# A recurrent mixer's low-rank products as 64x64 quarters at the end of the unit before

### What does this kernel compute?

```python
w_log = -softplus(-(w0 + einsum('btr,drc->dbtc', tanh(wd), w_up))) - 0.5
decay = exp(-exp(w_log))
a = sigmoid(a0 + einsum('btr,drc->dbtc', ad, a_up))
...
def step(s, inp):
    w, kk, a, k, v, r = inp
    sa = einsum('dbhij,dbhj->dbhi', s, kk)
    s = s * w[..., None, :] - sa[..., :, None] * (kk * a)[..., None, :] + v[..., :, None] * k[..., None, :]
    return s, einsum('dbhij,dbhj->dbhi', s, r)
```

### What does the change do?

The products of unit i+2 are made in slots 33 and 35 of iteration i, 512 tokens in the first and 256 in the second. Each of decay and rate is split into two quarters of 64 rows by 64 columns, and the decay goes to bank 7, the rate to bank 3. A slot has four quarters and two tanh. The sums on VectorE move from slots 2, 3, 4 to 0, 1, 2, and the exponentials on ScalarE from slots 7, 8, 9 to 3, 6, 9. The first Gram product into bank 3 waits for the tanh that reads it, and the first quarters of a unit wait for the last copy out of bank 3. Ahead of the loop the products of unit 0 stand closer together. Hunks that only rename the returned tuple are left out.

```diff
         norm = (i + 2) // 2 if i % 2 == EVEN and (i + 2) // 2 < DC else None
         tile = i // 2 if i % 2 == EVEN and 0 <= i < UNITS else None
         final = (i - MERGE) // 2 if i % 2 == ODD and i >= MERGE else None
-        return build, scan, prep, norm, tile, final
+        factors = i + 2 if i + 2 < UNITS else None
+        return build, scan, prep, norm, tile, final, factors
 
     ITERATIONS = range(-1, UNITS + 2)
     SLOTS_ = 36
     TURNED_AT = {13: (0, 8), 16: (8, NCH)}
+    FACTORS_AT = (33, 35)
     scan_order = ((0, 1, 2), (0, 2, 1))
 
     def solve_step(k):
...
                     pe.wait_ge(wk_ready, u + 1)
                     if 3 * u + b:
                         pe.wait_ge(kt_copied, 3 * u + b)
+                    if b == 0:
+                        pe.wait_ge(opened, 4 * min(u + 2, UNITS))
                     for i in range(4):
                         c = 4 * b + i
                         at = slice(c * L_CH, (c + 1) * L_CH)
...
                         pe.wait_ge(n_copied, 12 * u + n + 1)
                         by_head(y, Nn[:], Dd[:, u % 2, x_], False, last_).then_inc(y_done, 1)
 
-            def lora_product(k, u):
-                w, half = divmod(k // 2, 2)
+            def lora_products(half, u):
                 g, d = divmod(u, 2)
                 lo, hi = (LO, HI)[half]
-                if k == 0:
+                if half == 0:
                     pe.wait_ge(up_loaded, 16 * (g + 1))
+                    if u >= 2:
+                        pe.wait_ge(kt_copied, 3 * (u - 1))
                     if u == 0:
                         pass
                     elif d == 0:
...
                     else:
                         pe.wait_ge(opened, 4 * u)
                 else:
-                    pe.wait_ge(opened, 4 * u + k // 2)
-                nc.tensor.matmul(psum[:, 7, 0:hi - lo], up[:, w, d, :], lora[:, lo:hi], start=True, stop=True
-                                 ).then_inc(lora_up, 1)
+                    pe.wait_ge(opened, 4 * u + 2)
+
+                def quarter(w, col):
+                    return nc.tensor.matmul(psum[halves[col], (7, 3)[w], 0:hi - lo], up[halves[w], w, d, halves[col]],
+                                            lora[halves[w], lo:hi], start=True, stop=True)
+                quarter(0, 0)
+                quarter(1, 1)
+                quarter(0, 1).then_inc(lora_up, 1)
+                quarter(1, 0).then_inc(lora_up, 1)
 
             def head_sums(out, of):
                 for at in halves:
...
                     nc.tensor.matmul(psum[:, 7, :], gup[:, g, :], gd[:], start=True, stop=True).then_inc(gate_ready, 1)
 
             idle_turns(nc, T, 24)
-            lora_product(0, 0)
-            lora_product(2, 0)
+            lora_products(0, 0)
             norm_product(19, 0)
+            lora_products(1, 0)
             norm_product(24, 0)
             norm_product(27, 0)
-            lora_product(4, 0)
-            lora_product(6, 0)
             for i in ITERATIONS:
-                build, scanned, prep, norm, tile, final = stages(i)
+                build, scanned, prep, norm, tile, final, factors = stages(i)
                 for k in range(SLOTS_):
                     if build is not None:
                         solve(k, build)
...
                             fill(k, build)
                     if scanned is not None:
                         scan(k, scanned)
-                    if prep and k in (0, 2, 4, 6):
-                        lora_product(k, prep)
+                    if factors and k in FACTORS_AT:
+                        lora_products(FACTORS_AT.index(k), factors)
                     if tile is not None:
                         tile_product(k, tile, prep)
                     if norm is not None:
...
                     nc.scalar.activation(Ss[:, (n + 1) % 2], psum[:, 5, 0:L_CH], ACT.Copy, scale=pl[:, u % 3, c:c + 1]
                                          ).then_inc(s_copied, 1)
 
-            def open_lora(k, u):
-                w, half = divmod(k // 2, 2)
+            def open_lora(half, u):
                 g, d = divmod(u, 2)
                 lo, hi = (LO, HI)[half]
-                act.wait_ge(lora_up, 4 * u + k // 2 + 1)
-                if k == 0 and u:
+                if half == 0 and u:
                     act.wait_ge(q_ready, u)
                     act.wait_ge(wk_ready, u)
-                nc.scalar.activation((dec, aa)[w][:, lo:hi], psum[:, 7, 0:hi - lo], ACT.Tanh, scale=0.5,
-                                     bias=prm[:, g, 10 + 2 * w + d:11 + 2 * w + d]).then_inc(opened, 1)
+                for w in range(2):
+                    act.wait_ge(lora_up, 4 * u + 2 * half + w + 1)
+                    nc.scalar.activation((dec, aa)[w][:, lo:hi], psum[:, (7, 3)[w], 0:hi - lo], ACT.Tanh, scale=0.5,
+                                         bias=prm[:, g, 10 + 2 * w + d:11 + 2 * w + d]).then_inc(opened, 1)
 
             def exps(k, u):
-                if k == 7:
+                if k == 3:
                     act.wait_ge(less_ready, u + 1)
                     nc.scalar.activation(dec[:], dec[:], ACT.Exp, scale=-DECAY).then_inc(exps_ready, 1)
-                elif k == 8:
+                elif k == 6:
                     if u:
                         act.wait_ge(pl_ready, u)
                     nc.scalar.activation(eR[:], Lc[:], ACT.Exp, scale=-DECAY).then_inc(exps_ready, 1)
...
 
             open_lora(0, 0)
             norm_steps(17, 0)
-            open_lora(2, 0)
             norm_steps(20, 0)
-            open_lora(4, 0)
-            open_lora(6, 0)
-            for k in (7, 8, 9):
+            open_lora(1, 0)
+            for k in (3, 6, 9):
                 exps(k, 0)
             for i in ITERATIONS:
-                build, scanned, prep, norm, tile, final = stages(i)
+                build, scanned, prep, norm, tile, final, factors = stages(i)
                 for k in range(SLOTS_):
                     if build is not None:
                         solve(k, build)
...
                             fill(k, build)
                     if scanned is not None:
                         scan(k, scanned)
-                    if prep and k in (0, 2, 4, 6):
-                        open_lora(k, prep)
-                    if prep and k in (7, 8, 9):
+                    if prep and k in (3, 6, 9):
                         exps(k, prep)
+                    if factors and k in FACTORS_AT:
+                        open_lora(FACTORS_AT.index(k), factors)
                     if tile is not None and k in TURNED_AT:
                         tile_copies(k, tile)
                     if norm is not None:
...
                     dve.wait_ge(x_done, 12 * u + 3 * (lv - 1) + b + 1)
                     nc.vector.transpose(flat(Y[:, u % 3, batch(b)]), flat(X[:, batch(b)])).then_inc(y_back, 1)
 
-            def prepare(k, u):
-                g, d = divmod(u, 2)
+            def decays(k, u):
+                d = u % 2
 
                 def run(ap):
                     return ap if d == 0 else ap[:, ::-1]
-                if k == 2:
-                    dve.wait_ge(opened, 4 * u + 2)
+                if k == 0:
+                    dve.wait_ge(opened, 4 * u + 3)
                     nc.vector.tensor_scalar(dec[:], dec[:], 0.5, 0.5, ALU.mult, ALU.add).then_inc(shares_ready, 1)
-                elif k == 3:
+                elif k == 1:
                     dve.wait_ge(shares_ready, u + 1)
                     nc.vector.tensor_tensor_scan(run(Lc[:]), cst["reset"][:], run(dec[:]), 0.0, ALU.mult, ALU.add
                                                  ).then_inc(sums_ready, 1)
-                elif k == 4:
+                elif k == 2:
                     dve.wait_ge(sums_ready, u + 1)
                     nc.vector.tensor_tensor(dec[:], Lc[:], dec[:], ALU.subtract).then_inc(less_ready, 1)
-                elif k == 7:
+
+            def prepare(k, u):
+                g, d = divmod(u, 2)
+                if k == 7:
                     dve.wait_ge(opened, 4 * u + 4)
                     dve.wait_ge(kk_ready, 2 * (g + 1))
                     nc.vector.scalar_tensor_tensor(nrm[:], aa[:], 1.0, kk[:], ALU.add, ALU.mult).then_inc(b_ready, 1)
...
                     nc.vector.tensor_tensor(ob_tile(g), yb[:], psum[:, 7, :], ALU.mult).then_inc(ob_ready, 1)
 
             norms(11, 0)
-            for k in (2, 3, 4):
-                prepare(k, 0)
+            for k in range(3):
+                decays(k, 0)
             norms(25, 0)
             norms(28, 0)
             for i in ITERATIONS:
-                build, scanned, prep, norm, tile, final = stages(i)
+                build, scanned, prep, norm, tile, final, factors = stages(i)
                 for k in range(SLOTS_):
                     if build is not None:
                         solve(k, build)
...
                             fill(k, build)
                     if tile is not None and k in (6, 11):
                         bonuses(k, tile)
```

(4 more changed lines are left out.)

### Where does the old version spend its time?

How to read it: one execution, slowest core, us unless ns; L and a number is a source line. 1 busy time by engine, 2 the same in 40 slices (tenths; PEclk the granted TensorE clock), 3 DMA queues, 4 the chain that set the end, 5 groups by cost and what they waited for, 6 DMA issues and landing times. The chain is left out here.

```text
span 4425.4 us, 76116 instructions
## 1 busy us (share of the span) xinstructions
PE 3997.9 (90%) x30302; PEld 2848.3 (64%) x30302; DVE 2760.9 (62%) x5967; ACT 1446.1 (33%) x3210; POOL 900.1 (20%) x926
## 2 busy tenths in 40 slices
PE   7989999998999899998999999898999777778777
PEld 6747887755788687787888888686444333333332
DVE  5674433665533566755666666245777888888885
ACT  3353342344523335712444444322111111111111
POOL 1101110110201101110000000101344444444443
PEclk9999999999999999999999999898999999999999
DMA  4203443311443310131000000434999999999998
GB/s 127 86 30 109 154 141 99 103 36 39 157 144 128 117 57 20 63 132 51 19 18 26 24 18 6 151 111 164 388 409 420 416 415 415 409 409 417 412 415 334
DMA packets 149522, 795.01 MB, mean 180 GB/s; under 512 B 18808, under 2 KB 22120, under 8 KB 82352
## 3 DMA queue, kind: packets, MB, share of 16 engines
q0 software_dynamic: 84560, 574.75, 32.2%
q1 hardware_dynamic: 57120, 188.06, 13.0%
q10 hardware_dynamic: 7488, 27.30, 1.9%
HBM read 765.84 MB, written 20.00 MB: 178 GB/s over the span
## 5 line engine op out<-in xcount | busy, mean ns | idle before, releaser
L3224 PE MATMUL psum<-rows,diag 128*128 128x512 f32 x2048 | 1007.3, 642 | 226.7 <-ACT diag L3103 207.7
L3224 PEld LDWEIGHTS psum<-rows,diag 128*128 128x128 f32 x2048 | 410.4, 205 | 779.5 <-issue 765.9
L2922 POOL DMA_INDIRECT rows<-in_peer_uv,sel_idx x512 | 612.6, 1197 | 739.7 <-PE psum L3224 675.4
L2965 DVE SCALAR_TENSOR_TENSOR uh<-rows,h_rows 128x1024 f32<-128x1024 f32 x512 | 628.1, 1227 | 208.1 <-DMA rows<-in_peer_uv,sel_idx 183.1
L529 DVE TENSOR_TENSOR w_split_lo<-w_raw,w_split_hi 128x1024 fp32r<-128x1024 f32 (+1 forms) x271 | 326.2, 1214 | 497.6 <-ACT w_split_hi L516 493.2
L516 ACT CAST w_split_hi<-w_raw 128x1024 fp32r<-128x1024 f32 (+1 forms) x271 | 276.4, 1027 | 621.4 <-PE psum L465 396.7
L3096 ACT ACTIVATE g<-g 128x4 f32<-128x4 f32 x128 | 26.3, 205 | 1092.5 <-DVE g L2976 1092.5
L693 POOL TENSOR_TENSOR uT_lo<-normed_rows,uT_hi 128x512 fp32r<-128x512 f32 x64 | 90.2, 1410 | 661.2 <-ACT uT_hi L669 661.2
L465 PE MATMUL psum<-hT_mlp_hi,w_split_hi 128*128 128x512 f32 x512 | 201.3, 393 | 5.5 <-DVE hT_mlp_lo L261 5.5
L465 PE MATMUL psum<-hT_mlp_lo,w_split_hi 128*128 128x512 f32 x512 | 200.2, 391 | 0.0
L465 PE MATMUL psum<-hT_mlp_hi,w_split_lo 128*128 128x512 f32 x512 | 200.2, 391 | 0.0
(11 more groups left out here) (523 smaller groups left out, 8465.6 us busy)
## 6 DMA issues: line engine op xcount, KB each, us to landing
w_raw<-in_w_in SPq DMA_DIRECT2D x105, 512.0 KB, 4.1
w_raw<-in_w_up SPq DMA_DIRECT2D x64, 512.0 KB, 4.5
w_raw<-in_w_down SPq DMA_DIRECT2D x64, 512.0 KB, 4.4
amask_sb<-in_w_mod ACTq DMA_DIRECT2D x48, 512.0 KB, 3.7
wq<-in_peer_wq SPq DMA_DIRECT2D x24, 512.0 KB, 7.9
rows<-in_peer_uv,sel_idx POOLq DMA_INDIRECT x512, 12.6
qkpad<-in_w_out SPq DMA_DIRECT2D x12, 512.0 KB, 5.5
w_raw<-in_w_out SPq DMA_DIRECT2D x12, 512.0 KB, 4.3
```

The lines of the kernel that those rows point to most:

```text
L2922: nc.gpsimd.indirect_dma_start(out=rows[:, n % RB, :], out_offset=None, in_=I["peer_uv"], in_offset=bass.IndirectOffsetOnAxis(ap=sel[:, t, ...
L2965: nc.vector.scalar_tensor_tensor(prod[:], rows[:, n % RB, 0:D], 1.0, h[:, t, :], ALU.mult, ALU.mult, accum_out=dots[:, (n // BATCH) % 2, s ...
L3224: last = nc.tensor.matmul(psum[:, 2 * (t % 2) + half, :], diag[:, n % (2 * BATCH), :], rows[:, n % RB, D + half * NB:D + (half + 1) * NB], ...
```

### How long did it take before?

| | |
|---|---|
| time, median of 3 runs | 4435.7 us (4431.94 to 4444.57) |
| the profiled execution: time, span | 4427.04 us, 4425.4 us |
| busy share of the span: PE, DVE, ACT, POOL | 90%, 62%, 33%, 20% |
| mixer, 2080 to 2760 us, busy of 680 us: PE, DVE, ACT | 656.89, 447.54, 319.12 us |
| the same, mean of 40 us: PE, DVE, ACT | 38.64, 26.33, 18.77 us |
| VectorE, one each for a unit: shares, running sum, difference | 0.52, 1.74, 0.96 us |
| ScalarE, each of three exponentials for a unit | 0.84 to 0.86 us |

### What did the forecast say?

TensorE's in-order queue sets the mixer's pace. Unit ends and starts sum to 13 x 1.8 - 15 x 0.2 = +20 us with four quarters side by side, 13 x 3.0 - 3 = +36 with two; predicted 4462 us, 4420 to 4495.

### Did it help?

Change in run time: +1.0%.

The kernel after takes 4484.2 us (median of four runs, 4473.4 to 4490.2) against 4436.3 us before (median of four as well): a ratio of 1.0103, 95% interval 1.0078 to 1.0128, 48 us slower. The profiled execution's span grew from 4425.4 to 4480.4 us.

A forecast was written before the change was run, and what follows sets the result against it.

The forecast's parts named there:

- That the quarters run side by side: Mixer, low-rank products: a unit's quarters take about 1.3 us if all four run side by side, 2.6 if two.
- The end of the unit: TensorE waits for the copy of N behind two tanh: 1.8 to 3.0 us more at about 13 boundaries.
- The stall at the start: Slot 4: slot 3's mask about 1.7 us later, TensorE 1.9 us earlier, so it stands still for 3.6 us.
- The step that failed: Unit start: slots 4 and 6 lose the other two products, so this part nets only -0.2 us a unit.
- The strongest way to the other side: Mixer: stalls at both ends hide in slack, the removed 2.5 us x 15 come off, 4400 us; faster 0.22.

The follow-up runs named there:

- both waits undone: Sums and exponentials back in their old slots, plus ScalarE's copy of N ahead of the tanh and 256-token products in banks 1 and 2, against the kernel after: 4414.5 us.

### Why was the prediction right in its direction, and what it left out of the sum?

It forecast 26 us slower, 4462 us; the change was 48 us slower, 4484.2 us, within the range of 4420 to 4495.

**The main cause.** The change puts VectorE's running sum and its difference between the masks of a unit's first batches. The mask of slot 3, which must have read bank 3 before TensorE's next product into it, then comes late. TensorE, which takes its queue in order, stands still for 3.30 us in nearly every unit (49.5 us in all), and behind this its granted clock is at the lower of its levels, 1.2 in place of 2.4 GHz, for some 6 us (0.50 of full speed from 2415 to 2421 us). With the sums and the exponentials back in their old slots, and the quarters left where the change put them, the kernel took 4417.5 us: 67 us less than after the change, and 0.45% less than before it. With the exponentials alone back it took 4481.7 us, so these are not what cost the time. The quarters at the end of the unit are worth having, and it was the new place of the sums that cost more than they gave.

**That the quarters run side by side.** The prediction left open whether four 64x64 quarters run at once or two. Four quarters of 512 columns took 0.90 us, about what a pair alone takes (0.86 us), and TensorE's busy time on the low-rank products fell from 60.8 to 30.7 us. The forecast of 1.3 us for a unit's quarters does not follow from the 1.03 us that it read for a pair (with half as many columns again that is 1.5 us); 1.03 us is busy time, in which the pair overlaps what comes next, and the pace of 0.86 us gives the 1.3 us. The Trainium skill, TensorEngine Tiling (Array Packing), section Key Properties, has it that different tiles can load weights and multiply in parallel; the 0.90 us agree.

**The end of the unit.** It forecast that ScalarE's copy of N, which the last product of a unit's scan needs, would stand behind two tanh, and that a unit's end would grow from 1.5 to 3.3 us. It grew from 1.51 to 3.35 us, 1.84 us at 13 boundaries or 24 us. With the copy ahead of the tanh, and the smaller products in banks that need no tanh, the end took 2.22 us and the kernel 4459.6 us, 25 us less, of which the shorter end is 15 us.

**The stall at the start.** It forecast a stall of 3.6 us in slot 4, from a mask 1.7 us later and a TensorE 1.9 us earlier; it was 3.30 us, from 1.3 and 2.0 us. It forecast that the two products taken out behind it would make up for it, so that the start nets -0.2 us a unit, up to the second product of the solve's second step.

**The step that failed** is that last term. The start cost +1.80 us a unit (13.93 against 12.13 us); the forecast had taken the stretch behind the stall at the upper clock. The prediction named the clock, from an idle 1.1 us of the kernel before behind which it had halved for about 4 us, but priced it as something that may come on top, and put no term into the sum. With three pairs of products that nobody reads put into the stall, so that TensorE was idle for only 0.71 us, the stretch behind it took 3.59 us in place of 6.15, and the kernel 4460.9 us. The lower clock is thus 2.56 us a unit. The kernel with the exponentials alone back shows the same with no work added: behind the same stall of 3.29 us two of its units kept the upper clock and took 45.1 and 45.3 us, and six, in which the clock was down for most of the stretch, took 47.7 to 47.8 us. Without the lower clock the start would have come to -0.76 us, not far from the forecast; 2.56 us in 15 units would be 38 us, an estimate. By the same estimate the terms that the forecast did hold come to 13 x 1.84 - 15 x 0.76, some 13 us, so most of the 48 us is the term that it left out. The Trainium skill, Advanced Engine Details and Errata, section Clock Domains, has it that the array's clock is gated to 1.2 GHz when it is idle; the rows agree where the clock fell, with 0.42 us for four records behind the stall and 0.28 us later, but in the two units just named four records took 0.28 us straight behind the same stall.

**The sum as it was.** 13 x 1.84 + 15 x 1.80 = 51 us, against 52 us more between the first masks of the mixer's first and last unit, and 48 us in the medians. That this is so close is in part luck: the rest of a unit grew by 0.33 us as well, and about as much was gained since three units of the kernel before had lost 1.5 us each to the lower clock there, and none did after. The strongest way to the other side, that both stalls hide in slack and 2.5 us a unit come off, did not come: TensorE had been busy 38.6 of every 40 us, and both waits showed in the length of a unit.

What stays open is why the clock falls behind an idle 1.1 us, or behind the stall of 3.3 us, in some units and not in others. With the sums and the exponentials back and the end of the unit freed of the tanh too, it fell behind 1.1 us in three of the middle units. That kernel, at 4414.5 us, was no faster than the 4417.5 us without the second edit, also since some 0.5 of the 1.1 us that the end gained went again at the next start.

### What carries over to other kernels?

Work taken out of a full engine's queue gives its time back only as far as the engines that feed it deliver in time; here TensorE came 2.0 us earlier to a mask that came 1.3 us later, which is the stall of 3.3 us. A long operation of a second engine (the sum of 1.7 us) belongs behind the short ones that the first engine waits for, even where its own consumer would like it sooner. A stall of some us on TensorE is to be priced with the slower stretch that can follow it: here 3.3 us of standing still cost up to 2.6 us more.

### What did the runs show of the hardware that was not expected?

- Four fp32 quarters of 64 rows by 64 columns, on two row halves and two column halves, took 0.90 us for 512 columns, where one pair took 0.86 us: the second pair was nearly free.
- TensorE did more work and the kernel became faster: three pairs of unused products (2.6 us) in each stall took 23 us off; the mask that ends the stall came as late as before (7.77 us after the first Gram product, against 7.78), so the gain is the clock's.
- An idle 1.10 us ended with the clock at the upper level in one kernel (four records in 0.28 us at 2436.10 in the kernel after) and at the lower level in another (0.42 us at 2398.50 with both waits undone). A stall of 3.29 us also ended with either: 0.28 us at 2269.01 and 0.42 us at 2453.50, in two units of the kernel with the exponentials alone back.
